# Dilated values of a two-layer transformer program: projected with tokens over partitions, four blocks accumulated part by part

## What was changed

The weights of a pair are laid out as two slabs with the query and key tiles of the three dilations and one slab with the values of all three, 384 columns for each step of the contraction. TensorE projects six tiles as before; then it computes the values with the tokens stationary, for four blocks of 128 tokens, 384 columns moving. The four blocks take two banks of `e.A` and two of `e.S` and are accumulated together, each part of the slab being used for all four. ScalarE copies each block straight to `d_v`. The copies to `d_vt`, the transposes and the copies of their results are gone. The pieces placed between the projections move: those with m from 18 to 21 lie between the blocks of the first two parts, the last sums of squares (now in a bank of `e.A`) in the middle of the third part; the second are placed at m = 16 instead of 18. The orders of ScalarE and VectorE follow.

```diff
-    qkv = x["a_w_qkv_2"][0].reshape(D, 3, 3, PAIRS, P).transpose(0, 3, 1, 2, 4).reshape(D, -1)
+    qkv = x["a_w_qkv_2"][0].reshape(D, 3, 3, PAIRS, P).transpose(0, 3, 1, 2, 4)
+    qk = slabs_of(qkv[:, :, :, 0:2].reshape(D, -1), P).reshape(PAIRS, 2, 3, P, D).transpose(0, 1, 3, 2, 4)
+    v = slabs_of(qkv[:, :, :, 2].reshape(D, -1), 3 * P).reshape(PAIRS, 1, P, 3 * D)
+    qkv = np.concatenate([qk.reshape(PAIRS, 2, P, 3 * D), v], 1).reshape(-1, P, 3 * D)
...
 
         d_y = cut(work, 4096, KT, S)
         d_qk = [[[cut(work, 8192 + 1024 * par + S * x, S) for x in range(2)],
-                 *([cut(work, 10240 + 1024 * (g - 1) + S * x, S) for x in range(2)] for g in (1, 2))] for par in range(2)]
+                 [cut(work, 10240 + S * x, S) if par == 0 else cut(tables, N_DILATED + S * (1 + x), S) for x in range(2)],
+                 [cut(work, 11264 + S * x, S) for x in range(2)]] for par in range(2)]
         d_p = [cut(work, 12288, 2, 768), cut(work, 13824, 2, 768), cut(keep, 0, 2, 768)]
         d_pt = cut(keep, 1536, 3, S)
         d_v = cut(work, 15360, 3, NB, P)
         d_sq = [cut(work, 16896, S), hid[:, 1, :]]
-        d_vt = [cut(tables, N_DILATED + S * (1 + i), S) for i in range(2)]
...
             def values(u, k):
                 pe.wait_ge(copied, e.nth(copied))
                 if u == k == 0:
+                    pe.wait_ge(v_ready, e.nth(v_ready))
                     e.out_now = e.give(dil_out, e.out)
...
-            def turn_values(g):
-                pe.wait_ge(v_ready, e.nth(v_ready))
-                t = e.give(tp, e.tp)
-                for b in range(NB):
-                    mm = pe.transpose(turn_bank[t][:, b * P:(b + 1) * P], d_vt[g % 2][:, b * P:(b + 1) * P], ident)
-                mm.then_inc(tp.full[t], 1)
-
-            def sums():
+            def sums(last):
                 pe.wait_ge(squared, e.nth(squared))
-                s = e.give(e.S, e.sc)
+                ring, seat = (e.A, e.acc) if last else (e.S, e.sc)
+                s = e.give(ring, seat)
                 for x in range(2):
                     for b in range(NB):
                         at = 2 * (x * NB + b)
-                        mm = pe.matmul(e.S.bank[s][:, at:at + 2], d_sq[x][:, b * P:(b + 1) * P], K("head2"),
+                        mm = pe.matmul(ring.bank[s][:, at:at + 2], d_sq[x][:, b * P:(b + 1) * P], K("head2"),
                                        start=True, stop=True)
-                mm.then_inc(e.S.full[s], 1)
+                mm.then_inc(ring.full[s], 1)
...
                         spread(2)
-                        turn_values(2)
                     u, k = divmod(m - 10, 3)
...
-                    if m in (8, 18, 26):
-                        sums()
-                    if m in (22, 23):
-                        turn_values(m - 22)
+                    if m in (8, 16, 24):
+                        sums(m == 24)
...
-            for t in range(9):
+            for t in range(6):
...
+            e.slab.next()
+            seats = [e.give(e.A, e.acc) for _ in range(2)]
+            seats += [e.give(e.S, e.sc) for _ in range(2)]
+            rings = [e.A, e.A, e.S, e.S]
+            for i in range(PARTS):
+                p = e.take(part, e.part)
+                for b in range(NB):
+                    out, tokens = rings[b].bank[seats[b]][:, 0:3 * P], slice(b * P, (b + 1) * P)
+                    for kt in (2 * i, 2 * i + 1):
+                        w = slice(kt % 2 * 3 * P, (kt % 2 + 1) * 3 * P)
+                        mm = pe.matmul(out, x_hi[:, kt, tokens], w_hi[p][:, w], start=kt == 0, stop=False)
+                        if e.owed is not None:
+                            mm.then_inc(part.free[e.owed], 1)
+                            e.owed = None
+                        pe.matmul(out, x_lo[:, kt, tokens], w_hi[p][:, w], start=False, stop=False)
+                        mm = pe.matmul(out, x_hi[:, kt, tokens], w_lo[p][:, w], start=False, stop=kt == KT - 1)
+                    if i == PARTS - 1:
+                        mm.then_inc(rings[b].full[seats[b]], 1)
+                    if i < 2 and b % 2 == 1:
+                        between(18 + 2 * i + b // 2)
+                    if (i, b) == (2, 1):
+                        between(24)
+                e.owed = p
...
-            def value_tile(g):
+            def value_blocks():
+                if attending:
+                    e.sc.pos += 3 + 16
                 if project:
-                    s = e.take(e.A, e.acc)
-                    act.activation(d_vt[g % 2], e.A.bank[s][:, :], ACT.Copy).then_inc(v_ready, 1)
-                    act.drain().then_inc(e.A.free[s], 1)
-
-            def values_turned(g):
-                t = e.take(tp, e.tp)
-                act.activation(d_v[:, g, :, :].rearrange("p b d -> p (b d)"), turn_bank[t][:, :],
-                               ACT.Copy).then_inc(tp.free[t], 1)
+                    e.sc.pos += 2
+                    for b, (ring, seat) in enumerate([(e.A, e.acc)] * 2 + [(e.S, e.sc)] * 2):
+                        s = e.take(ring, seat)
+                        x = act.activation(d_v[:, :, b, :], ring.bank[s][:, 0:3 * P].rearrange("p (g d) -> p g d", g=3),
+                                           ACT.Copy)
+                        if b == NB - 1:
+                            x.then_inc(v_ready, 1)
+                        act.drain().then_inc(ring.free[s], 1)
+                    e.acc.pos += 1
...
                 act_root_rows(e, tp, e.tp, rows_dilated)
-                values_turned(2)
...
             out_tile(3)
-            value_tile(0)
             turned(0, 1)
             out_tile(4)
             w_hi_part(6)
             turned(0, 2)
             out_tile(5)
+            swap_in(1, 0)
+            turned(1, 0)
             exp(2)
-            turned(1, 0)
             out_tile(6)
             out_part(1)
-            swap_in(1, 0)
+            turned(1, 1)
             w_hi_part(7)
-            turned(1, 1)
             turned(1, 2)
+            swap_in(1, 1)
+            turned(2, 0)
             exp(3)
-            turned(2, 0)
-            swap_in(1, 1)
             w_hi_part(8)
             turned(2, 1)
             out_part(2)
+            swap_in(2, 0)
             turned(2, 2)
             w_hi_part(9)
             turned(3, 0)
             out_part(3)
-            value_tile(1)
+            w_hi_part(10)
             turned(3, 1)
+            w_hi_part(11)
             turned(3, 2)
-            w_hi_part(10)
-            swap_in(2, 0)
-            w_hi_part(11)
+            swap_in(2, 1)
             if attending:
                 s = e.take(dil_out, e.out)
                 act.activation(out, dil_out.bank[s][:, :], ACT.Copy).then_inc(dil_out.free[s], 1)
                 e.seat(pv_done).pos += 3
             if not project:
+                value_blocks()
                 return
-            values_turned(0)
+            w_hi_part(12)
             act_table(e, ACT.Sqrt)
-            swap_in(2, 1)
-            values_turned(1)
-            w_hi_part(12)
             w_hi_part(13)
-            value_tile(2)
             act.wait_ge(cols_kept, e.nth(cols_kept))
             act.activation(root, root, ACT.Sqrt, scale=1.0 / HALF, bias=small[:, 120:121]).then_inc(rooted, 1)
+            act.drain()
             act_table(e, ACT.Exp)
             w_hi_part(14)
+            value_blocks()
...
             def keep_sums(g):
                 if project:
-                    s = e.take(e.S, e.sc)
+                    ring, seat = (e.A, e.acc) if g == 2 else (e.S, e.sc)
+                    if g == 2:
+                        e.acc.pos += 2
+                        e.sc.pos += 2
+                    s = e.take(ring, seat)
                     dve.tensor_copy(d_sums[:, :, g, :],
-                                    e.S.bank[s][:, 0:16].rearrange("p (x c) -> p x c", x=2)).then_inc(cols_kept, 1)
-                    dve.drain().then_inc(e.S.free[s], 1)
+                                    ring.bank[s][:, 0:16].rearrange("p (x c) -> p x c", x=2)).then_inc(cols_kept, 1)
+                    dve.drain().then_inc(ring.free[s], 1)
...
             keep_sums(0)
-            value_tile()
             out_tile(2)
             weigh(1)
             out_tile(3)
             mask(2)
             w_lo_part(6)
             out_tile(4, 5)
+            rope(1, 0)
             weigh(2)
             out_tile(6)
             out_part(1)
             mask(3)
-            rope(1, 0)
             w_lo_part(7)
+            rope(1, 1)
             weigh(3)
             out_part(2)
             out_part(3)
-            rope(1, 1)
             w_lo_part(8)
+            keep_sums(1)
             w_lo_part(9)
-            keep_sums(1)
-            value_tile()
+            rope(2, 0)
             w_lo_part(10)
-            rope(2, 0)
             w_lo_part(11)
             if attending:
                 e.seat(copied).pos += 8
@@ -2353,7 +2369,6 @@
             rope(2, 1)
             w_lo_part(12)
```

(19 more changed lines are left out.)

## What the kernel has to compute

```python
N_HEADS, HEAD_DIM, N_DIL = 16, 64, 3
DIL_WINDOWS, DIL_RATES = (128, 512, 2048), (1, 4, 16)

def dilated_mixer(u, w_qkv, q_gain, k_gain, w_o):
    b, s, _ = u.shape
    qkv = (u @ w_qkv).reshape(b, s, N_DIL, 3, N_HEADS, HEAD_DIM)
    outs, lses = [], []
    for g in range(N_DIL):
        q = rope(rms_norm(qkv[:, :, g, 0], q_gain[g]))
        k = rope(rms_norm(qkv[:, :, g, 1], k_gain[g]))
        o, lse = dilated_attention(q, k, qkv[:, :, g, 2], DIL_WINDOWS[g], DIL_RATES[g])
        outs.append(o.astype(jnp.float32))
        lses.append(lse)
    w = jax.nn.softmax(jnp.stack(lses, axis=0), axis=0)
    o = jnp.sum(w[..., None] * jnp.stack(outs, axis=0), axis=0).astype(u.dtype)
    return o.reshape(b, s, N_HEADS * HEAD_DIM) @ w_o
```

## The kernel as it stood

| what | value |
|---|---|
| time, median of 3 | 3812.08 us (3808.28 to 3814.58) |
| profiled execution, its own time | 3804.64 us |
| its span | 3802.9 us |
| PE busy | 3621.9 us, 95% of the span |
| PE weight loads busy | 2946.7 us, 77% |
| DVE busy | 1925.5 us, 51% |
| ACT busy | 1436.0 us, 38% |
| chain that ended last: PE, DVE, issue, ACT | 84%, 8%, 3%, 3% |
| mean granted TensorE clock | 0.978 |

### One profiled run, no edit

How to read it: one execution, slowest core, us unless ns; L and a number is a source line. 1 busy time by engine, 2 the same in 40 slices (tenths; PEclk the granted TensorE clock), 3 DMA queues, 4 the chain that set the end, 5 groups by cost and what they waited for, 6 DMA issues and landing times.

```text
span 3802.9 us, 50067 instructions
## 1 busy us (share of the span) xinstructions
PE 3621.9 (95%) x19324; PEld 2946.7 (77%) x19324; DVE 1925.5 (51%) x3902; ACT 1436.0 (38%) x2538; POOL 107.4 (3%) x183
## 2 busy tenths in 40 slices
PE   7989989999999999999999989999899998889999
PEld 6779976788887888777777768888788886678887
DVE  5856746555455545555555544333433345764333
ACT  3251132432233222465556543223332234863222
POOL 0000001010001000000000000000000000000000
PEclk9999999999998999999999989999999999999999
DMA  6200036235543554211111212232223221012222
GB/s 243 95 1 1 1 128 226 89 121 176 187 147 125 192 177 146 81 67 51 51 51 50 73 54 89 89 111 89 90 83 117 72 75 45 2 45 89 87 91 78
DMA packets 47161, 359.77 MB, mean 95 GB/s; under 512 B 5217, under 2 KB 5601, under 8 KB 28129
## 3 DMA queue, kind: packets, MB, share of 16 engines
q1 hardware_dynamic: 23472, 269.31, 19.4%
q0 software_dynamic: 23472, 87.50, 6.9%
HBM read 354.69 MB, written 2.10 MB: 94 GB/s over the span
## 4 chain that ended last, share of the span: by engine, by line
PE 84%; DVE 8%; issue 3%; ACT 3%; DVEq 1%; DMA 0%; PEld 0%; ACTq 0%; PEldq 0%; POOL 0%; SPq 0%; POOLq 0%
PE bank L843 22%; PE bank L848 21%; PE bank L849 21%; PE bank L1679 5%; PE bank L2012 1%; PE bank L2029 1%; PE bank L2000 1%; PE bank L984 1%; PE bank L2485 1%; PE bank L2452 1%; DVE w_lo_sb L1280 1%; PE bank L1988 1%; PE bank L805 1%; PE bank L823 1%; PE bank L2474 1%
## 5 line engine op out<-in xcount | busy, mean ns | idle before, releaser
L843 PE MATMUL bank<-x_hi_sb,w_hi_sb 128*128 128x512 f32 x2936 | 1174.4, 400 | 59.6 <-DVE x_lo_sb L1422 15.7
L849 PE MATMUL bank<-x_hi_sb,w_lo_sb 128*128 128x512 f32 x2936 | 1151.4, 392 | 0.0
L848 PE MATMUL bank<-x_lo_sb,w_hi_sb 128*128 128x512 f32 x2936 | 1151.1, 392 | 0.0
L843 PEld LDWEIGHTS bank<-x_hi_sb,w_hi_sb 128*128 128x128 f32 x2936 | 555.5, 189 | 211.5 <-issue 66.1
L1103 ACT ACTIVATE w_hi_sb<-slab_sb 128x1024 fp32r<-128x1024 f32 (+2 forms) x555 | 507.1, 937 | 499.4 <-PE bank L843 312.0
L1280 DVE TENSOR_TENSOR w_lo_sb<-slab_sb,w_hi_sb 128x1024 fp32r<-128x1024 f32 (+2 forms) x555 | 580.8, 1078 | 187.4 <-ACT w_hi_sb L1103 172.2
L849 PEld LDWEIGHTS bank<-x_hi_sb,w_lo_sb 128*128 128x128 f32 x2936 | 555.0, 189 | 119.6
L848 PEld LDWEIGHTS bank<-x_lo_sb,w_hi_sb 128*128 128x128 f32 x2936 | 556.1, 189 | 109.2
L1446 DVE TENSOR_TENSOR hid_sb<-silu_gate_sb,bank 128x512 f32<-128x512 f32 x110 | 75.6, 687 | 602.1 <-PE bank L849 602.1
L843 PE MATMUL bank<-hid_hi_sb,w_hi_sb 128*128 128x512 f32 x880 | 342.8, 390 | 0.0
L849 PE MATMUL bank<-hid_hi_sb,w_lo_sb 128*128 128x512 f32 x880 | 342.6, 389 | 0.0
(11 more groups left out here) (361 smaller groups left out, 3742.4 us busy)
## 6 DMA issues: line engine op xcount, KB each, us to landing
slab_sb<-weights SPq DMA_DIRECT2D x79, 2048.0 KB, 7.9
keep_sb<-ada POOLq DMA_DIRECT2D x133, 512.0 KB, 4.5
slab_sb<-weights SPq DMA_DIRECT2D x44, 1536.0 KB, 6.5
slab_sb<-weights SPq DMA_DIRECT2D x20, 1280.0 KB, 6.0
tables_sb<-ada POOLq DMA_DIRECT2D x14, 512.0 KB, 6.2
work_sb<-ada POOLq DMA_DIRECT2D x13, 512.0 KB, 8.0
h_sb<-x SPq DMA_DIRECT2D x4, 512.0 KB, 6.7
out<-h_sb SPq DMA_DIRECT2D x8, 256.0 KB, 2.0
```

What stands on the lines that cost most here:

```text
L843: mm = pe.matmul(out, w_hi[p][:, w], hi, start=first, stop=False)
L848: pe.matmul(out, w_hi[p][:, w], lo, start=False, stop=False)
L849: return pe.matmul(out, w_lo[p][:, w], hi, start=False, stop=last)
```

## On the chip

Slower: a run takes 0.97% more time than it did.

The changed kernel takes 3846.71 us (3846.23 to 3848.94, four runs), against 3812.51 us before in the same comparison: a ratio of 1.0097, with a 95% interval of 1.0082 to 1.0111. It is slower by about 35 us, 0.97%, and the forecast was 3804 us.

The account below looks back on a forecast made before the run. TensorE was taken to bound the dilated stage. Removed transposes (-10.6 us), exchanged products (+2) and moved work (+1) summed to about -8 us, giving 3804 us, range 3790 to 3820.

Parts of the forecast that it names:

- TensorE sets the pace: Dilated stage: TensorE is busy 78.26 of 80 us, so its own work and any growth of its few waits count.
- a small net cost of about 1 us: Dilated stage: moved sums, six query and key tiles in a row and banks for the values together cost about 1 us.
- named as a risk: Attention in the dense six tiles: VectorE gets fuller, scores may wait beyond 12.8 us; values need both score banks free.
- the time that the last sums gained: End of each pair: last sums of squares end some 6 us ahead, giving the chain of roots room.
- The strongest counter-case: Dense six tiles: TensorE waits 3 us more in each of eight pairs for masks and score banks; 3827 us; slower 0.16.
- The removed transposes: Dilated stage: 96 transposes in 24 groups of four go, at 0.44 us a group, saving 10.6 us.
- The price of the 96 products that replace 72 in each pair: Projections: same columns, steps of about 0.175 us at 384 columns by interpolation, 16.8 us for 16.5; token loads cost nothing.
- The 2 us that the exchange was to cost: Projections: 96 products of 384 columns for 72 of 512 cost about 2 us more over eight pairs.
- The net gain that was forecast: Whole kernel: -10.6 + 2 + 1, about -8 us, to 3804 us; faster had chance 0.5.
- a few us may come back: End of each pair: with the last sums of squares earlier, a few us may return around the chain of roots.

## Afterwards

### Why the prediction was wrong

**The main cause.** The kernel became slower because the values, in their new place, wait for a PSUM bank at the end of a chain through all three engines, and because TensorE then runs on at half clock. The chain is: second sums of squares, their copy by VectorE, ScalarE's squares of the third query tile, its copies for the rotation, a weight part on both engines, and the rotation, which frees the bank. The wait is 4.9 us in each of eight pairs, 39.4 us in all. The link that made it late is one reused buffer: ScalarE waited 4.0 us to write the squares of the third query tile over the second ones. With these squares in SBUF of their own (called the squares apart below), and nothing else in the order of the work moved, the kernel took 3798.8 us instead of 3846.7, and 0.33% less than the kernel before.

**"TensorE sets the pace" was right, "a small net cost of about 1 us" for what was moved was the step that failed.** The prediction allowed the moved sums, the dense query and key tiles and the banks for the values 1 us together. One dependence in the new order cost about 50 us: the changed kernel took 3846.7 us, and 3798.8 us with that one dependence gone. It has two parts. With products that compute nothing put into the wait, of its length, the kernel took 3826.4 us and the clock stayed at full level; so the half clock costs 20 us. The other 28 us go with the wait itself, which fell by 31 us, from 39.4 to 8.3 us, with the squares apart.

**The mechanism was named as a risk, but for the wrong resource.** The prediction saw that VectorE might be late and that the values need the banks of the ring of scores. The scores' wait for masks did not grow (12.8 us before, 12.1 us after), and the score banks were free 7 us before the values began. What was late was a bank of the projections' ring. That ring has three banks. The first value block takes that of the oldest tile, and the second, 6 products later but asked for at the same time, that of the third query tile. A single tile would have needed only the oldest. With the blocks laid in the score banks first, and each bank asked for only when its block begins, the kernel took 3798.3 us in one run, with 4.1 us of such waits.

**What could have been read from the diff.** The squares of two tiles have one buffer each, and the change set the second sums at m = 16 and the third query tile at m = 12 to 14. ScalarE's `swap_in(2, 0)` can start on that tile at m = 14, and its buffer is free only behind m = 16. Before, the second sums stood at m = 18 and the third query tile ended at m = 20, so that the buffer was free before the tile was there. I looked at the time that the last sums gained, not at what the second lost.

**The strongest counter-case had the right shape and half the size.** It put 3 us a pair on waits for masks and score banks, 3827 us. The wait was 4.9 us, and the half clock behind it, 2.5 us a pair, was in no term. That the kernel with the wait filled landed at 3826.4 us is luck: it spends 4.9 us a pair and not 3, and all the rest of it gained more than the 8.6 us that the counter-case allowed. The trace of the kernel before had such stretches (a clock of 0.96 in two of the slices of 80 us, each with a stop of TensorE of 1.9 or 2.0 us in it), and it was not asked what a wait in each pair would do to the clock.

**The removed transposes were sized rightly.** Forecast were 0.44 us a group and 10.6 us. Put back into the kernel with the squares apart, 24 groups cost 15 us (ratios 1.0007 and 0.9967), of which the trace gives them 0.41 us each, 10 us. The rest goes with two stops of TensorE, of 2.3 and 2.5 us, that the kernel without the groups does not have, and with the lower clock behind them; what causes the stops is open.

**The price of the 96 products that replace 72 in each pair was right.** The prediction interpolated 0.175 us for 384 columns; the steps are 0.17 us (1973.08 to 1973.25 in the timeline), so that the loads of tokens, 0.19 us each, stay hidden. The 2 us that the exchange was to cost were not measured by themselves. The Trainium skill (TensorE: Matmul & The Clock Gate, "Back-to-back issue gap") gives, for an isolated product at full clock, the columns over 2.4 GHz plus 2.5 ns, which would be an estimate of 0.162 us; the trace has some 0.01 us more, and goes ahead of it.

**The net gain that was forecast exists, but its terms differ.** About 8 us were expected; with the squares apart the kernel is 0.33% faster than before (interval 0.23 to 0.43%), about 12 us. So the moves, without that dependence, brought a few us where the prediction had a cost of 1 us. Between 1,550 and 2,210 us the waits ahead of products of 512 columns fall from 13.0 to 4.4 us, which the prediction had only as "a few us may come back", while the values bring 7.5 us of their own in that stretch. And the kernel before runs about 5 us at half clock behind each of its two stops of TensorE, about 5 us lost by an estimate from products 0.43 us apart instead of 0.23; with the squares apart that is gone. No run takes these parts one by one.

### What to carry to other kernels

When work is regrouped, go through each buffer that is written again, and ask which reader stands later now than the writer: a wait like that shows first on an engine that is half idle, and reaches the busy one as a missing bank. Blocks accumulated together take several banks of a ring at once, so that a younger tile in the ring must be consumed too, not only the oldest; begin them in the banks that are free first, and ask for each bank only when its block begins. Price a wait of the busiest engine with the half clock behind it: here 4.9 us of idleness cost another 2.5 us.

### What the runs showed of the hardware that was not expected

- The granted clock followed the waits closely. With 4.9 us of idleness a pair it fell to 0.50 for about 5 us of work in the pair looked at. With the second sums of squares placed two pieces earlier (3811.1 us in one run), the wait looked at was 2.4 us; the clock fell too, but for less: the products were 0.32 us apart for 3 us. The kernel before ran about 5 us at half clock behind stops of only 1.9 and 2.0 us. Behind the wait of 1.05 us that was looked at it did not fall. Filling the wait of 4.9 us with products that compute nothing made the kernel 20 us faster.
- A product of 128 columns with full float32 operands stands in the trace as two entries of 0.11 us each (44 products were 88 entries in 9.75 us), while a transpose of the same size stands as one, of 0.10 us. The filling was twice as long as meant.
